# One 2 MB transfer instead of four quarters for the first weight chunk of a two-layer encoder kernel

## The chip, the cores and the metric

The kernel is one program on all 8 cores of one Trainium2 chip. Each core computes 64 of the 512 rows of the result; the cores do not talk to each other. The metric is the device time of the slowest core in microseconds, the median of several runs. Cores 0 to 3 lie on one die and cores 4 to 7 on the other.

## What is computed

The reference has two layers. The first mixes tokens by a gated MLP over chunks of 128 positions, the second by sliding-window attention. Each is followed by a PEER layer, in which every token picks 16 experts for each of 8 heads by product keys and gathers their rows from two tables of 16384 rows. The change touches only the very start of the first layer:

```python
h = rmsnorm(x, mix_norm_g[i])
z = jax.nn.gelu(h @ w_in + b_in)
u, v = z[..., :GMLP_HALF], z[..., GMLP_HALF:]
v = layernorm(v, ln_g, ln_b)
...
y = u * v.reshape(B, S, GMLP_HALF)
return y @ w_out + b_out
```

All is float32, `w_in` is 1024 x 6144 and `w_out` is 3072 x 1024.

## The kernel before

The weights of the first layer come as one stream of 18 chunks, each 128 partitions x 4096 float32 (2 MB): six for the v half of `w_in` (chunks 0 to 5), six for the u half, six for `w_out`. SP issues their transfers in order into four buffers `raw` (lines 332 to 344). Chunk 4 and the later ones wait until the buffer is free, by the semaphore `lo_done`.

A float32 product is made of bf16 products: every chunk is split into a high part (a cast on ScalarE, ACT, `split_hi`, line 513) and a low part (the chunk less its high part, on VectorE, DVE, `split_lo`, line 746). Both go into one of three buffers `wsp`. TensorE (PE) multiplies high by high and low by high for all eight slices of 128 inputs, then high by the chunk's low part (`v_chunk`, line 1194), adds the bias by one more matmul (line 1199), does the same for 64 further tokens (lines 1208 and 1212), and only then frees the `wsp` buffer (`split_used`).

The bias matmul reads two bf16 tiles, `bias_rows` and `bias_pick`. GpSimd (POOL) makes them in `bias_pieces`: after the three small transfers of `in_v_bias` (line 411) have landed it runs twice through lines 389, 391 and 394, then 396, 399, 402 and 404, one after the other. `bias_pick` of line 404 is the last.

Chunk 0 is special. SP loads it in four quarters of 128 x 1024, with a semaphore for each: `quarter_loaded0` to `quarter_loaded2`, and `raw_loaded[0]` for the fourth. ACT (`first_norm`, lines 523 to 538) casts the normed, turned input `hTf` to bf16 in two halves (line 533) and casts two quarters behind each half (`first_quarter`, line 521); last it casts the 64 further tokens (line 538). DVE takes the low parts of the input (lines 770 and 773) behind the casts and then the low part of chunk 0. PE's first matmuls wait for one quarter's cast each.

After its three first chunks ACT takes chunk 3 (`gmlp`, line 543: it needs the transfer of chunk 3 and the `wsp` buffer that chunk 0 used), and only behind that the two gelu activations of chunk 0 (lines 547 and 550). PE's third chunk writes the PSUM bank that they read, so `v_chunk(2)` waits for them (line 1180).

```python
for half in range(2):
    act.wait_ge(sem("hTf_ready"), half + 1)
    nc.scalar.copy(hT[0][:, 4 * half:4 * half + 4, :], hTf[:, 4 * half:4 * half + 4, :]) \
        .then_inc(sem("hT_hi"), 1)
    first_quarter(2 * half)
    first_quarter(2 * half + 1)
```

Of the kernel before, what the change touches and what calls it, by code (L numbers as in the profile page):

```python
# [37 lines left out]
CH = 4096  # L38
# [3 lines left out]
QUARTERS = 4  # L42
# [3 lines left out]
RAW = 4  # L46
# [22 lines left out]
def build(nc, x_main, x_prev, stream, columns, rows, v_bias, mix_main, mix_prev, b_s, peer_gain, keys,  # L69
          u_table0, v_table0, u_table1, v_table1, qkv_bias, qk_gain, rope, key_mask, sinks, out):  # L70
    u_tables, v_tables = [u_table0, u_table1], [v_table0, v_table1]
    with ExitStack() as ctx:
        def sb(name, shape, dt=F32):
            return ctx.enter_context(nc.sbuf_tensor(name, shape, dt))
# [3 lines left out]
        def sem(name):  # L78
            if name not in sems:
                sems[name] = ctx.enter_context(nc.semaphore(name))  # L80
            return sems[name]
# [4 lines left out]
        raw = [sb(f"raw{b}", [P, CH]) for b in range(RAW)]  # L86
# [134 lines left out]
        raw_loaded = [sem(f"raw_loaded{b}") for b in range(RAW)]  # L221
# [15 lines left out]
        def direct_place(i):  # L237

            b = i % (RAW + WSP)
            if b < RAW:  # L240
                if i >= RAW + WSP:
                    b = (0, 3, 1, 2)[b]
                r = (NSPLIT + b) % RAW
                before = (NSPLIT + b - r) // RAW
                return raw[r], raw_loaded[r], before + i // (RAW + WSP)
            return wsp[b - RAW], wide_loaded[b - RAW], i // (RAW + WSP)
# [45 lines left out]
        def parts(c):  # L292

            w = wsp[c % WSP]
            return [w[:, 0:CH // 2].bitcast(BF16), w[:, CH // 2:CH].bitcast(BF16)]
# [13 lines left out]
        @block.sync  # L309
        def _(sp):  # L310
            def attention_constants():

                sp.wait_ge(sem("dot_done0"), PIECE)
                sp.dma_start(rope_t, rope).then_inc(sem("rope_loaded"), 16)
                sp.dma_start(qkg.rearrange("p s n -> p (s n)"), qk_gain.partition_broadcast(P)) \
                    .then_inc(sem("rope_loaded"), 16)
                for z in range(2):
                    at = slice(OWN * z, OWN * z + OWN)
                    sp.dma_start(rope_h[at, :, :], rope[OWN:P, 2:4, :]).then_inc(sem("rope_loaded"), 16)
                    kv = SLOTS * HD + 2 * HD * z  # L320
                    sp.dma_start(halo_bias[at, :], qkv_bias[z, kv:kv + 2 * HD].partition_broadcast(OWN)) \
                        .then_inc(sem("attn_loaded"), 16)
                    sp.dma_start(bqkv[at, :], qkv_bias[z].partition_broadcast(OWN)).then_inc(sem("attn_loaded"), 16)
                    sp.dma_start(sink[at, :], sinks[z].partition_broadcast(OWN)).then_inc(sem("attn_loaded"), 16)
                sp.wait_ge(sem("mid_ready"), 6)
                for r in range(2):
                    sp.dma_start(mask[HD * r:HD * r + 1, :], key_mask).then_inc(sem("mask_loaded"), 16)
                    sp.dma_start(out_row[OWN * r:OWN * r + 1, :], rows[1:2, 512 * r:512 * r + 512]) \
                        .then_inc(sem("mask_loaded"), 16)
            sp.dma_start(xres[:, :], x_main).then_inc(sem("x_loaded"), 16)  # L330
            sp.dma_start(xe, x_prev).then_inc(sem("xe_loaded"), 16)
            for c in range(NSPLIT):
                if c >= RAW:
                    sp.wait_ge(lo_done, 2 * (c - RAW + 1))
                if c == 0:

                    for q in range(QUARTERS):
                        at = slice(CH // QUARTERS * q, CH // QUARTERS * (q + 1))
                        loaded = sem(f"quarter_loaded{q}") if q < QUARTERS - 1 else raw_loaded[0]
                        sp.dma_start(raw[0][:, at], stream[0, :, at]).then_inc(loaded, 16)  # L340
                else:
                    sp.dma_start(raw[c % RAW][:, :], stream[c]).then_inc(raw_loaded[c % RAW], 16)
                if c == 1:
                    sp.dma_start(spread_row[:, :], b_s).then_inc(sem("bs_loaded"), 16)
            for i in range(RAW + WSP):
                dst, loaded, _n = direct_place(i)
                if i < RAW:
                    sp.wait_ge(lo_done, 2 * (NSPLIT - RAW + i + 1))
                elif i < RAW + WSP - 1:
                    sp.wait_ge(split_used, NSPLIT - WSP + i - RAW + 1)  # L350
                else:
                    sp.wait_ge(sem("gmlp_out"), 2)
                sp.dma_start(dst[:, :], stream[NSPLIT + i]).then_inc(loaded, 16)
            attention_constants()
            sp.wait_ge(sem("q_mm"), PH)
            sp.wait_ge(sem("score_mm"), PH)
            sp.wait_ge(sem("row_added0"), TOPK * PH - 4)
            for i in (D_WO, D_WO + 1, D_Q1, D_Q1 + 1, D_Q1 + 3, D_Q1 + 2):
                dst, loaded, _n = direct_place(i)
                if i == D_WO + 1:  # L360
                    sp.wait_ge(sem("row_added0"), TOPK * PH - 2)
                elif i == D_Q1 + 3:
                    sp.wait_ge(sem("q_proj"), 2)
                elif i == D_Q1 + 2:
                    sp.wait_ge(sem("kv_mm"), 4)
                sp.dma_start(dst[:, :], stream[NSPLIT + i]).then_inc(loaded, 16)
            sp.wait_ge(sem("dot_done0"), 2 * OWN_ROWS)
            sp.dma_start(gain_b[:, :], peer_gain[1].partition_broadcast(P)).then_inc(sem("gain_loaded1"), 16)
            sp.wait_ge(sem("out_ready"), 1)
            for half in range(2):  # L370
                sp.dma_start(out[:, 512 * half:512 * half + 512], x2c[OWN * half:OWN * half + OWN, :]) \
                    .then_inc(sem("out_stored"), 16)
            sp.wait_ge(sem("out_stored"), 32)
# [129 lines left out]
        def _(act):  # L503
# [9 lines left out]
                    nc.scalar.copy(parts(c)[0][:, at], raw[c % RAW][:, at]).then_inc(hi_done, 1)  # L513

            def first_quarter(q):
                if q < QUARTERS - 1:
                    act.wait_ge(sem(f"quarter_loaded{q}"), 16)
                else:
                    act.wait_ge(raw_loaded[0], 16)
                at = slice(CH // QUARTERS * q, CH // QUARTERS * (q + 1))  # L520
                nc.scalar.copy(parts(0)[0][:, at], raw[0][:, at]).then_inc(hi_done, 1)  # L521

            def first_norm():
                act.wait_ge(sem("epsilon_ready"), 1)
                link(nc.scalar.activation(root[:, 7:8], epsilon[:, 0:1], ACT.Sqrt))
                for n, (rows_, src, col) in enumerate(((P, xres[:, :], 0), (OWN, xe, 1))):
                    act.wait_ge(sem("x_loaded" if n == 0 else "xe_loaded"), 16)
                    link(nc.scalar.activation(junk[0:rows_, :], src, ACT.Square, accum_out=ss[0:rows_, col:col + 1]))
                    nc.scalar.activation(root[0:rows_, col:col + 1], ss[0:rows_, col:col + 1], ACT.Sqrt, scale=1.0 / D,
                                         bias=epsilon[0:rows_, 0:1]).then_inc(sem("root_ready"), 1)  # L530
# [6 lines that stand above are left out]
                act.wait_ge(sem("hTf_ready"), 3)  # L537
                nc.scalar.copy(heT[0], heTf).then_inc(sem("hT_hi"), 1)
# [1123 lines left out]
```

## Time and profile before

| what | us |
|---|---|
| median of 3 runs | 873.29 |
| lowest and highest of these | 870.61 and 879.49 |
| the profiled execution, a run of its own | 869.02 |
| span of its slowest core (core 5) | 867.3 |
| spans of its 8 cores | 853.1 to 867.3 |

A span runs from the first to the last instruction of one core; the 1.7 us between the span of core 5 and the execution's time lie around it. All times within a profile count from the start of the span of the core that is named. Where no core is named, it is core 5.

### The profile page before, as it was taken

How to read it: one execution, taken by the hardware profiler on the slowest of the kernel's cores; microseconds unless marked ns; L12 is line 12 of the kernel's file. 1: busy time of each engine (PE TensorE's matmuls, PEld its weight loads, DVE VectorE, ACT ScalarE, POOL GpSimd, SP SyncE). 2: the span in 40 equal slices, each digit the busy share in tenths (PEclk: the TensorE clock that was granted, in tenths of full speed). 3: DMA queues.
4: the chain of work that ended last, by engine and by line, in shares of the span. 5: the costliest groups of instructions: out<-in, count | busy, mean ns of one | idle time of the engine just before them, and what ended most of it. 6: DMA issues, size and time to landing. Idle time of an engine off the chain costs nothing.

```text
span 867.3 us, 8230 instructions; the slowest of 8 cores (853.1 to 867.3 us)
## 1 busy us (share of the span) xinstructions
PE 559.6 (65%) x2855; PEld 218.9 (25%) x2855; DVE 495.8 (57%) x1105; ACT 220.9 (25%) x463; POOL 424.5 (49%) x448
## 2 busy tenths in 40 slices
PE   4899999867575354434434389878774555555566
PEld 2457965433221010100000033213342100000111
DVE  4857899486586786868784500201268455453442
ACT  4655855223111201120220042210331202001110
POOL 6211560066576565655665756550027755554550
PEclk9899989988676555555555599999797555555557
DMA  9999959999999999999999999997969999999994
GB/s 270 341 335 322 312 185 312 326 329 309 331 328 338 320 328 326 326 330 321 341 329 323 323 332 325 331 333 259 328 227 315 332 311 322 295 328 314 333 315 180
DMA packets 62258, 270.63 MB, mean 312 GB/s; under 512 B 7395, under 2 KB 7779, under 8 KB 58378
## 3 DMA queue, kind: packets, MB, share of 16 engines
q0 software_dynamic: 55856, 202.76, 71.5%
q1 hardware_dynamic: 6362, 67.36, 23.5%
q8 instruction: 23, 0.38, 0.2%
q14 instruction: 17, 0.14, 0.0%
HBM read 269.83 MB, written 0.26 MB: 311 GB/s over the span
## 4 chain that ended last, share of the span: by engine, by line
DMA 60%; PE 14%; DVE 12%; POOL 8%; issue 5%; ACT 2%; POOLq 0%; DVEq 0%; ACTq 0%
DMA arena<-in_u_table,arena 45%; DMA raw<-in_v_table,arena 7%; DMA arena<-in_v_table,arena 7%; DVE arena L1012 4%; PE mid L1194 3%; POOL arena L472 3%; DVE wsp L746 3%; PE pair L1208 2%; PE acc L1417 2%; POOL raw L482 2%; POOL arena L482 1%; PE bank L1226 1%; PE acc L1260 1%; DMA arena<-in_v_bias 1%; PE bank L1534 1%
## 5 line engine op out<-in xcount | busy, mean ns | idle before, releaser
L472 POOL DMA_INDIRECT arena<-in_u_table,arena x192 | 185.1, 964 | 271.5 <-DVE arena L1012 134.4
L1417 PE MATMUL acc<-raw,arena 128*64 128x512 f32 x424 | 166.1, 872 | 128.4 <-DMA raw<-in_v_table,arena 113.5
L1012 DVE SCALAR_TENSOR_TENSOR arena<-arena,mid 128x1024 f32<-128x1024 f32 x128 | 156.0, 1219 | 127.6 <-DMA arena<-in_u_table,arena 123.8
L1417 PE MATMUL acc<-arena 128*64 128x512 f32 x344 | 135.2, 871 | 105.9 <-DMA arena<-in_v_table,arena 104.8
L482 POOL DMA_INDIRECT raw<-in_v_table,arena x106 | 101.7, 960 | 43.0 <-PE acc L1417 24.6
L679 ACT ACTIVATE arena<-arena 128x4 f32<-128x4 f32 x48 | 9.9, 205 | 405.4 <-DVE arena L1012 405.4
L746 DVE TENSOR_TENSOR wsp<-raw,wsp 128x2048 bf16<-128x2048 f32 x36 | 86.9, 2444 | 21.6 <-ACT wsp L513 21.6
L482 POOL DMA_INDIRECT arena<-in_v_table,arena x86 | 84.0, 977 | 29.0 <-issue 16.6
L1417 PEld LDWEIGHTS acc<-raw,arena 128*64 128x64 f32 x424 | 31.9, 176 | 253.7 <-issue 203.5
L1417 PEld LDWEIGHTS acc<-arena 128*64 128x64 f32 x344 | 25.6, 176 | 203.1 <-issue 175.0
L1012 DVE SCALAR_TENSOR_TENSOR arena<-arena,pair 128x1024 f32<-128x1024 f32 x48 | 58.5, 1218 | 31.4 <-DMA arena<-in_u_table,arena 30.9
L513 ACT CAST wsp<-raw 128x2048 bf16<-128x2048 f32 x34 | 62.9, 1900 | 35.2 <-PE pair L1212 19.1
L669 ACT ACTIVATE arena<-twin,arena 128x64 f32<-128x64 f32 x192 | 54.7, 338 | 62.7 <-PE acc L1417 54.4
L1335 PE MATMUL pair<-raw,arena 128*64 128x256 f32 x320 | 41.1, 415 | 1.2 <-ACT gain_b L654 0.8
L1194 PE MATMUL mid<-wsp,arena 128*128 128x512 bf16 x144 | 38.1, 422 | 4.9 <-ACT wsp L521 1.9
L1260 PE MATMUL acc<-wsp,arena 128*128 128x512 bf16 x144 | 34.7, 401 | 1.2 <-DVE arena L806 0.7
L1226 PE MATMUL bank<-arena,wsp 128*128 128x128 bf16 x576 | 33.0, 219 | 0.1
L1226 PEld LDWEIGHTS bank<-arena,wsp 128*128 128x128 bf16 x576 | 32.3, 98 | 0.9 <-issue 0.3
L1340 PE MATMUL pair<-ident,arena 128*128 128x128 f32 x24 | 6.2, 349 | 39.3 <-ACT arena L614 39.3
L1335 PEld LDWEIGHTS pair<-raw,arena 128*64 128x64 f32 x320 | 24.7, 151 | 19.1 <-issue 10.2
L1012 DVE SCALAR_TENSOR_TENSOR arena<-arena,gain_b 128x1024 f32<-128x1024 f32 x16 | 19.6, 1223 | 9.4 <-DMA arena<-in_u_table,arena 9.3
L447 POOL TENSOR_TENSOR arena<-arena,cols 128x384 f32<-128x384 f32 x8 | 12.3, 1537 | 23.4 <-issue 23.4
(274 smaller groups left out, 603.2 us busy)
## 6 DMA issues: line engine op xcount, KB each, us to landing
raw<-in_stream SPq DMA_DIRECT2D x25, 2048.0 KB, 15.0
wsp<-in_stream SPq DMA_DIRECT2D x5, 2048.0 KB, 20.3
arena<-in_u_table,arena POOLq DMA_INDIRECT x192, 17.8
raw<-in_stream SPq DMA_DIRECT2D x4, 512.0 KB, 10.8
raw<-in_v_table,arena POOLq DMA_INDIRECT x106, 20.4
arena<-in_v_table,arena POOLq DMA_INDIRECT x86, 20.1
xres<-in_x_main SPq DMA_DIRECT2D x1, 512.0 KB, 4.1
arena<-in_mix_main POOLq DMA_DIRECT2D x1, 512.0 KB, 13.2
```

The costliest lines, as they stand in the source:

```text
L472: pool.indirect_dma_start(u_rows[g % U_RING], None, u_tables[layer], bass.IndirectOffsetOnAxis(ap=expert[:, r, k:k + 1], axis=0)) \
L482: pool.indirect_dma_start(v_row(layer, v), None, v_tables[layer], bass.IndirectOffsetOnAxis(ap=expert[:, r, k:k + 1], axis=0)) \
L513: nc.scalar.copy(parts(c)[0][:, at], raw[c % RAW][:, at]).then_inc(hi_done, 1)
L669: nc.scalar.activation(diag[v % DIAGS], twin[:, 0:OWN], ACT.Copy, scale=dots[:, r, k:k + 1]).then_inc(sem("diag_ready" + n), 1)
L746: nc.vector.tensor_tensor(parts(c)[1][:, at], raw[c % RAW][:, at], parts(c)[0][:, at], ALU.subtract).then_inc(lo_done, 1)
L1012: nc.vector.scalar_tensor_tensor(u_rows[g % U_RING], u_rows[g % U_RING], 1.0, x_, ALU.mult, ALU.mult, accum_out=dots[:, r, k:k + 1]).then_ ...
L1194: mm = nc.tensor.matmul(bank, hT[a_][:, k, :], w[b][:, k, :], start=i == 0 and k == 0, stop=False)
L1208: nc.tensor.matmul(bank_e[OWN * z:OWN * z + OWN, 0:256], heT[a_][:, k, :], w[b][:, k, 256 * z:256 * z + 256], start=first and k == 0 and i ...
L1226: mm = nc.tensor.matmul(bank[:, at], w[b][:, k, at], hT[a_][:, k, :], start=k == 0 and i == 0, stop=k == KT - 1 and i == 2)
L1260: mm = nc.tensor.matmul(accs[half], y_T[c % 2][a_][:, f, :], w[b][:, f, 512 * half:512 * half + 512], start=False, stop=c == NOUT - 1 and ...
L1335: mm = nc.tensor.matmul(bank[OWN * z:OWN * z + OWN, 0:256], x_, w[:, k, 256 * z:256 * z + 256], start=k == 0, stop=k == KT - 1)
L1417: mm = nc.tensor.matmul(acc_[OWN * half:OWN * half + OWN, :], diag[v % DIAGS], v_row(layer, v)[:, 512 * half:512 * half + 512], start=laye ...
```

## The change

The four transfers of chunk 0 become one of 2 MB, as all other chunks have it. The four casts of ACT stay and stay in their order, but each of them now waits for the whole chunk.

```diff
             for c in range(NSPLIT):
                 if c >= RAW:
                     sp.wait_ge(lo_done, 2 * (c - RAW + 1))
-                if c == 0:
-
-                    for q in range(QUARTERS):
-                        at = slice(CH // QUARTERS * q, CH // QUARTERS * (q + 1))
-                        loaded = sem(f"quarter_loaded{q}") if q < QUARTERS - 1 else raw_loaded[0]
-                        sp.dma_start(raw[0][:, at], stream[0, :, at]).then_inc(loaded, 16)
-                else:
-                    sp.dma_start(raw[c % RAW][:, :], stream[c]).then_inc(raw_loaded[c % RAW], 16)
+                sp.dma_start(raw[c % RAW][:, :], stream[c]).then_inc(raw_loaded[c % RAW], 16)
...
             def first_quarter(q):
-                if q < QUARTERS - 1:
-                    act.wait_ge(sem(f"quarter_loaded{q}"), 16)
-                else:
-                    act.wait_ge(raw_loaded[0], 16)
+                act.wait_ge(raw_loaded[0], 16)
                 at = slice(CH // QUARTERS * q, CH // QUARTERS * (q + 1))
                 nc.scalar.copy(parts(0)[0][:, at], raw[0][:, at]).then_inc(hi_done, 1)
```

Line numbers behind the first edit are 7 lower in the changed kernel, and 10 lower behind the second. On SP's queue this is the start of the program, from the inputs to the last chunks of the first layer's stream; `-` is the kernel before.

```order
 L330 DMA xres<-in_x_main 128x1024
 L331 DMA arena<-in_x_prev 64x1024
-L340 DMA raw<-in_stream 128x1024 x4
-L342 DMA raw<-in_stream 128x4096
-L344 DMA gain_b<-in_b_s 1x1024
-L342 DMA raw<-in_stream 128x4096 x16
+L335 DMA raw<-in_stream 128x4096 x2
+L337 DMA gain_b<-in_b_s 1x1024
+L335 DMA raw<-in_stream 128x4096 x16
```

Chunk 0 now stands as the first of two whole chunks; the rest of the queue is the same and in the same order. On ACT, these are the casts of the input and of the chunks 0 to 2 before, with the semaphores that each waits for:

```order
L533 CAST arena<-arena 128x512 [waits hTf_ready]
L521 CAST wsp0<-raw0 128x1024 [waits quarter_loaded0]
L521 CAST wsp0<-raw0 128x1024 [waits quarter_loaded1]
L533 CAST arena<-arena 128x512 [waits hTf_ready]
L521 CAST wsp0<-raw0 128x1024 [waits quarter_loaded2]
L521 CAST wsp0<-raw0 128x1024 [waits raw_loaded0]
L538 CAST arena<-arena 128x512 [waits hTf_ready]
L513 CAST wsp1<-raw1 128x2048 [waits raw_loaded1] x2
```

And these are the same casts in the changed kernel:

```order
L523 CAST arena<-arena 128x512 [waits hTf_ready]
L511 CAST wsp0<-raw0 128x1024 [waits raw_loaded0] x2
L523 CAST arena<-arena 128x512 [waits hTf_ready]
L511 CAST wsp0<-raw0 128x1024 [waits raw_loaded0] x2
L528 CAST arena<-arena 128x512 [waits hTf_ready]
L506 CAST wsp1<-raw1 128x2048 [waits raw_loaded1] x2
```

No instruction of ACT has changed its place. What has moved is the wait: the first cast of the chunk now stands behind the whole transfer, and the second cast of the input stands behind two such casts.

## Rows read from the trace of the kernel before

**Rows 1.** Spans and mean granted TensorE clock of four cores.

```profile
core 2: 866.6 us, clock 0.722
...
core 4: 862.4 us, clock 0.726
core 5: 867.3 us, clock 0.719
core 6: 865.4 us, clock 0.725
```

**Rows 2.** Chain that ended last, core 5: start us, us, what.

```profile
3.12 8.98 DMA arena<-in_v_bias
...
12.24 0.61 POOL arena L389
...
19.37 2.55 POOL arena L396
...
24.20 0.20 POOL chunk_at L402
...
24.45 2.77 POOL arena L404
...
27.36 0.37 PE mid L1199
```

**Rows 3.** Timeline, core 5: start us, us, engine, line, what [idle before <-releaser].

```profile
10.98 1.04 ACT L521 CAST wsp<-raw 128x1024 bf16<-128x1024 f32 x1 [0.88 <-DMA raw<-in_stream]
...
15.96 1.04 ACT L521 CAST wsp<-raw 128x1024 bf16<-128x1024 f32 x1 [0.19 <-DMA raw<-in_stream]
...
22.31 3.70 ACT L513 CAST wsp<-raw 128x2048 bf16<-128x2048 f32 x2 [4.79 <-DMA raw<-in_stream]
...
40.48 0.38 ACT L550 ACTIVATE arena<-pair 128x256 f32<-128x256 f32 x1
...
44.46 2.76 PE L1194 MATMUL mid<-wsp,arena 128*128 128x512 bf16 x12
...
177.93 1.07 POOL L472 DMA_INDIRECT arena<-in_u_table,arena  x1 [55.08 <-DVE arena L956]
```

**Rows 4.** Timeline, core 4.

```profile
11.18 1.99 ACT L521 CAST wsp<-raw 128x1024 bf16<-128x1024 f32 x2
...
16.74 5.45 DVE L746 TENSOR_TENSOR wsp<-raw,wsp 128x2048 bf16<-128x2048 f32 x2
...
40.43 5.35 PE L1194 MATMUL mid<-wsp,arena 128*128 128x512 bf16 x24 [2.50 <-ACT arena L550]
...
173.90 1.07 POOL L472 DMA_INDIRECT arena<-in_u_table,arena  x1 [55.07 <-DVE arena L956]
```

**Rows 5.** Timeline, core 1.

```profile
19.40 4.90 DVE L746 TENSOR_TENSOR wsp<-raw,wsp 128x2048 bf16<-128x2048 f32 x2
...
25.11 4.49 DVE L746 TENSOR_TENSOR wsp<-raw,wsp 128x2048 bf16<-128x2048 f32 x2 [0.81 <-ACT wsp L513]
25.38 0.37 PE L1199 MATMUL mid<-arena 18*128 18x512 bf16 x1
...
41.80 5.35 PE L1194 MATMUL mid<-wsp,arena 128*128 128x512 bf16 x24 [2.60 <-ACT arena L550]
```

**Rows 6.** Windows, core 5: busy time (and instructions) by engine, PEclk, DMA share, GB/s.

```profile
28.00:32.00 4.00, 4.00 (x46) 3.34 (x42) 3.05 (x2) 3.69 (x2) 0.00 (x0) 0.57 1.00 324
```

**Rows 7.** Timeline, core 2.

```profile
16.43 1.04 ACT L521 CAST wsp<-raw 128x1024 bf16<-128x1024 f32 x1 [0.21 <-DMA raw<-in_stream]
...
43.99 3.20 PE L1194 MATMUL mid<-wsp,arena 128*128 128x512 bf16 x14
```

**Rows 8.** Timeline, core 6.

```profile
16.91 1.04 ACT L521 CAST wsp<-raw 128x1024 bf16<-128x1024 f32 x1 [0.24 <-DMA raw<-in_stream]
...
43.35 3.83 PE L1194 MATMUL mid<-wsp,arena 128*128 128x512 bf16 x17 [0.16 <-issue]
```

**Rows 9.** DMA issues at 47 to 50 us, core 5: KB each, us to landing.

```profile
arena<-in_mix_main POOLq DMA_DIRECT2D x1, 512.0 KB, 13.2
```

## The prediction

> **What bounds the kernel now.** I read the list of cores first, then the chain of waits, then the timelines of the first 45 us, core by core. The list of cores [rows 1] shows core 5 as the slowest, with cores 2 and 6 close behind, and core 4 some 5 us ahead. The reader is to see that this lead is an early one. On cores 4 and 5 the first expert gather is issued at 173.90 and 177.93 [rows 3, 4], which leaves 862.4 - 173.9 = 688.5 us and 867.3 - 177.9 = 689.4 us for all that follows. So 4.0 of the 4.9 us between the two cores are there before the gathers begin. They are there at the third chunk already: its first matmul starts at 40.43 on core 4 and at 44.46 on core 5, 4.03 us apart. What the change does to the start of the third chunk reaches the end one to one.
>
> Where do the 4 us come from? The chain of core 5 [rows 2] begins with a transfer that the change does not touch, the three small ones of the v bias, which land at 3.12 + 8.98 = 12.10. Then POOL splits the bias, line after line, until 24.45 + 2.77 = 27.22, and PE's bias matmul at 27.36 waited for that. The quarters are not in this chain at all: PE had finished with chunk 0's weights and waited. POOL was slow because DVE subtracted at the same time: line 396 took 2.55 us where line 389, with the same shape, took 0.61 earlier, and line 402 took 0.20 where it met no subtraction.
>
> The wait costs twice. After it PE runs at the lower of its two levels for a while: granted clock 0.57 from 28 to 32 us [rows 6], mostly 1.2 GHz. From the bias matmul to the third chunk core 5 needs 44.46 - 27.36 = 17.10 us. Core 1, which did not wait for POOL, needs 41.80 - 25.38 = 16.42, and of that the last 2.60 are a wait for ACT's gelu [rows 5], so 13.82 us of work. That gelu is a floor for everybody: ACT does it behind the casts of chunk 3, that is, behind a transfer, and on core 5 it ends at 40.48 + 0.38 = 40.86.
>
> **The change part by part.** SP issues one transfer where it issued four. Nobody waits for SP in this stretch; chunk 1 lands when the stream has brought it (22.31, 6.35 us after chunk 0), and I leave that time, and with it the floor of 40.86, as it is. I also let the whole chunk land when the fourth quarter does now, at T0 = 15.96 on core 5, since the same bytes lie ahead of it. Bounds: the last three quarters came in 15.96 - 10.98 = 4.98 us, 1.57 MB at 316 GB/s, and chunk 1 at 2.10 MB / 6.35 us = 330 GB/s. At that pace the three would have come 0.2 us sooner. What the first quarter could save before 10.98 no row shows. I allow 3 us sooner as an estimate, and 1 us later for a last row of the larger transfer that is slow. I take T0 unchanged, the value nearest to the row.
>
> The Trainium skill (DMA: Bandwidth & Descriptors, section "Measured (HBM→SBUF, 128 partitions, SWDGE, issued from GpSimd)") asks for transfers of 1 MiB or more, since smaller ones get less of the bandwidth; by that rule chunk 0 would land sooner. The rows show 316 against 330 GB/s, so in this stream the rule would be worth 0.2 us for the three quarters.
>
> ACT loses the early start. Before, its first cast began at 10.98, now at T0. How long the work behind it takes where nothing interrupts it, core 4 shows [rows 4]: from the first cast at 11.18 (two quarters, the input's second half, two quarters, the further tokens, and DVE's line 773) to DVE's first subtraction at 16.74 are 5.56 us. So the subtraction of chunk 0 begins at 15.96 + 5.56 = 21.52. ACT itself is done a little earlier, still before chunk 1 lands at 22.31. It waited 4.79 us there [rows 3], so the cover is enough. It would be gone if chunk 0 landed more than 1 us later.
>
> The subtraction of a chunk takes 4.49 us where POOL is quiet [rows 5]: it ends at 26.01. From there to the bias matmul are four matmuls; on core 1 the subtraction ends at 19.40 + 4.90 = 24.30 and the bias matmul starts at 25.38, that is 1.08 later. So PE is ready for the bias at 27.09, where it was 27.36. That is the point of the whole case: the late chunk costs nothing on core 5, because PE waited for POOL until then anyway.
>
> And POOL is no longer late. It reaches line 396 at 19.37 as before, 2.15 us ahead of DVE's first subtraction. Lines 396, 399 and 402 alone are 0.61, 0.20 and 0.20 us (line 399 taken like 402, with the same shape), with gaps of about 0.1 us; line 404 starts near 20.7, and even held as long as before (2.77) it ends near 23.5, 3.6 us before PE asks for it.
>
> DVE itself is behind by some microseconds, but the low part of chunk 1 (4.49 us, to about 30.5) is read after chunk 0 and the spread rows, and by chunk 3 DVE waits for ACT again. SP waits for the low part of chunk 0 to reload its buffer; it comes at 26 us, while the chunks 2 and 3 are still on their way, so the stream has no gap.
>
> So PE goes from its last subtraction to the bias matmul without a wait, as on core 1, and I give it core 1's 13.82 us: the third chunk could start at 27.09 + 13.82 = 40.91, right at ACT's floor of 40.86. In all that is T0 + 24.95. Against 44.46 core 5 gains 3.55 us and ends at 863.8. Core 2 has T0 = 16.43, so 41.38 instead of 43.99 [rows 7]: 2.6 us, to 864.0. Core 6 has 16.91, so 41.86 instead of 43.35 [rows 8]: 1.5 us, to 863.9. Core 4 sits on its floor already, as its wait for line 550 shows, and stays at 862.4. The slowest span falls from 867.3 to 864.0, by 3.3 us, and the profiled execution from 869.02 to 865.7. That execution lies 4.3 us under the median of the runs shown, 873.29; on their scale the forecast is 870.0. A measurement of this kernel can tell about 1% (9 us) from no change, so this counts as the same.
>
> **Rivals.** First, the clock does not play along. PE now has nothing to do from the end of its transposes until T0 + 1, longer than before, and if it then runs at 1.2 GHz as in rows 6, it needs core 5's 17.10 us instead of 13.82: 27.09 + 17.10 = 44.19, a gain of 0.3 us, 873.0 us. For it: core 5 runs low there now, right behind an idle PE. Against it: on core 1 the bias matmul comes right behind the last four matmuls, as it now would on core 5, and no low stretch follows. This is also the case in which the change is simply hidden.
>
> Second, the slower side: the bias lands later. Its three small transfers go through POOL's queue beside the stream, whose rows now are 16 KB instead of 4 KB. A transfer of POOL's queue beside 16 KB rows took 13.2 us for 512 KB, eight rows for each of the 16 DMA engines [rows 9]: at most 1.65 us a row. Three small transfers, one row each on an engine, could thus be up to 5 us later; the other end is 0, since they needed 8.98 us beside the 4 KB rows. It decides at about 1.2 us: from there on lines 399, 402 and 404 fall behind the start of DVE's subtractions at 21.52, which then run without a gap, one every 2.25 us, and each line comes out only at the end of one. With line 396 caught too, the four end near 23.8, 26.0, 28.3 and 30.5; line 404 needs some of its own time, so the bias matmul comes near 31.1. With the low clock, 31.1 + 17.1 = 48.2, that is 3.7 us later than now: 877.0 us. Against it: the rows of the input, which stand first in both kernels, are what the bias mostly waits beside.
>
> The Trainium skill (DMA: Bandwidth & Descriptors, section "Queues, rings and completion order") says that each DMA engine takes turns between its queues, a packet at a time; that is the mechanism of this second rival, and it speaks against the change. No row here shows a turn by itself. On POOL and DVE the same skill (SBUF — State Buffer, section "Who interferes with whom") says that whichever of the two starts first holds the ports they share for its whole instruction; the 2.55 and 0.61 us of rows 2 agree.
>
> Third, the chunk lands sooner, up to 3 us. Then ACT's floor moves with the stream, but DVE's subtractions begin sooner too, and POOL is caught as before: the bias matmul stays near 27. With the faster clock some 1.5 us are left beyond the forecast, 868.5 us.
>
> **How the numbers follow.** The forecast (870.0) gets 0.45, the clock (873.0) 0.28, the late bias (877.0) 0.17, the early landing (868.5) 0.10. The runs shown scatter from 2.7 under to 6.2 over their median, which I lay around each case in part: a range from 865 to 878, in which all four lie. Faster or slower by over 1% would need 9 us, which no case gives, only a case together with scatter: 0.04 on either side, 0.92 within.
>
> **What would show it.** Right: on core 5 the first cast near 16, the first subtraction near 21.5, lines 396 to 404 short and done by 24, the bias matmul near 27 with no idle time put down to POOL, and a third chunk that starts near 41 with its wait put down to line 550. Wrong in its core: a bias matmul that still waits for line 404 (late bias), a granted clock near 0.5 around 30 us (the clock), or a first cast well before 15 or after 17.5 us (T0). A first gather later than 178 us on core 5 would make the sign wrong.

## The result and the profile after

| | before | after |
|---|---|---|
| median, us (17 runs each) | 874.11 | 881.44 |
| the profiled execution, us | 869.02 | 879.18 |
| span of its slowest core, us | 867.3 (core 5) | 877.4 (core 2) |

The ratio of after to before is 1.0073, with a 95% interval of 1.0051 to 1.0096, about 6.4 us slower. The medians are over all runs; the ratio leaves out those in which the cores of one die ran for longer at a lower granted clock (one of the 17 after). The change is below the 1% that the prediction called measurable, but its sign is plain, and it is not the forecast one.

In the profiled execution after, core 2 is now the slowest:

```profile
core 2: 877.4 us, clock 0.728
core 5: 876.8 us, clock 0.727
core 7: 861.8 us, clock 0.723
```

The next table has three points of every core's timeline, before and after, in us. The first is the start of POOL's first cast of the bias, which waits for the three small transfers (line 389 before, 382 after).

| core | bias landed | third chunk starts | first gather issued |
|---|---|---|---|
| 0 | 10.75, 15.15 | 40.84, 52.25 | 174.06, 185.72 |
| 1 | 11.52, 14.28 | 41.80, 50.20 | 175.24, 183.66 |
| 2 | 11.39, 15.72 | 43.99, 54.61 | 177.45, 187.85 |
| 3 | 10.88, 14.11 | 44.06, 50.42 | 177.49, 183.90 |
| 4 | 10.68, 14.48 | 40.43, 48.37 | 173.90, 181.59 |
| 5 | 12.24, 13.59 | 44.46, 48.55 | 177.93, 182.00 |
| 6 | 12.08, 15.62 | 43.35, 52.95 | 176.60, 186.45 |
| 7 | 10.95, 13.50 | 45.60, 46.05 | 179.07, 179.51 |

The bias lands 1.4 to 4.4 us later on every core, the third chunk starts 0.5 to 11.4 us later, and the first gather follows the third chunk within 0.3 us. The mean of the eight first gathers goes from 176.5 to 183.8, by 7.3 us, against 6.4 us of time. The loss is made in the first 55 us.

How it is made stands in the timeline of core 5 after (start us, us, engine, line, operation [idle before <-what ended it]); its rows answer to those of [rows 2, 3]:

```profile
13.59 0.60 POOL L382 CAST arena<-arena 18x512 bf16<-18x512 f32 x1 [7.20 <-DMA arena<-in_v_bias]
14.40 1.99 ACT L511 CAST wsp<-raw 128x1024 bf16<-128x1024 f32 x2 [2.71 <-DMA raw<-in_stream]
...
19.97 10.27 DVE L736 TENSOR_TENSOR wsp<-raw,wsp 128x2048 bf16<-128x2048 f32 x4
...
21.13 2.55 POOL L389 CAST arena<-arena 18x512 bf16<-18x512 f32 x1
...
22.43 3.70 ACT L506 CAST wsp<-raw 128x2048 bf16<-128x2048 f32 x2 [3.10 <-DMA raw<-in_stream]
...
23.66 2.23 POOL L392 TENSOR_TENSOR chunk_at<-ident 18x6 f32<-18x6 f32 x1
...
25.89 1.04 PE L1184 MATMUL mid<-wsp,arena 128*128 128x512 bf16 x4 [1.58 <-DVE wsp L736]
25.97 2.12 POOL L395 TENSOR_TENSOR chunk_at<-chunk_at,ident 18x6 f32<-18x6 f32 x1
28.15 2.76 POOL L397 CAST arena<-chunk_at 18x768 bf16<-18x768 f32 x1
...
31.06 0.58 PE L1189 MATMUL mid<-arena 18*128 18x512 bf16 x1 [4.13 <-POOL arena L397]
...
36.50 3.70 ACT L506 CAST wsp<-raw 128x2048 bf16<-128x2048 f32 x2 [4.37 <-PE pair L1202]
...
48.55 5.35 PE L1184 MATMUL mid<-wsp,arena 128*128 128x512 bf16 x24
...
182.00 1.07 POOL L465 DMA_INDIRECT arena<-in_u_table,arena  x1 [55.05 <-DVE arena L946]
```

The reader is to see four lines of POOL (389, 392, 395 and 397; 396, 399, 402 and 404 before) that run beside DVE's subtractions, which have no gap from 19.97 to 30.24. Lines 392 and 395 are 18 x 6 elements, 0.20 us by [rows 2], and take 2.23 and 2.12. PE had nothing left at 25.89 + 1.04 = 26.93 and waits 4.13 us for POOL. ACT's wait at 36.50 is a consequence: the cast of chunk 3 needs the buffer that PE frees only behind the bias matmul.

On core 2 the bias lands later still, and six lines are caught instead of four; its timeline:

```profile
15.72 0.60 POOL L382 CAST arena<-arena 18x512 bf16<-18x512 f32 x1 [8.86 <-DMA arena<-in_v_bias]
...
20.44 4.18 POOL L384 TENSOR_SCALAR arena<-arena,row_at 18x512 bf16<-18x512 bf16 x1
...
20.99 15.08 DVE L736 TENSOR_TENSOR wsp<-raw,wsp 128x2048 bf16<-128x2048 f32 x6
...
24.70 2.20 POOL L387 TENSOR_TENSOR arena<-arena 18x512 f32<-18x512 bf16 x1
...
33.99 2.76 POOL L397 CAST arena<-chunk_at 18x768 bf16<-18x768 f32 x1
...
36.90 0.58 PE L1189 MATMUL mid<-arena 18*128 18x512 bf16 x1 [9.91 <-POOL arena L397]
```

The windows of core 2 tell what PE loses besides the wait (busy time and instructions of PE, PEld, DVE, ACT and POOL, then PEclk, DMA share, GB/s):

```profile
25.00:30.00 5.00, 1.04 (x4) 0.31 (x4) 5.00 (x3) 3.05 (x3) 4.93 (x3) 0.76 0.96 321
30.00:35.00 5.00, 0.00 (x0) 0.00 (x0) 5.00 (x3) 1.84 (x2) 4.86 (x3) 0.50 1.01 351
35.00:40.00 5.00, 3.10 (x27) 2.33 (x29) 1.07 (x1) 0.00 (x0) 1.75 (x1) 0.50 1.00 331
40.00:45.00 5.00, 4.84 (x35) 2.77 (x33) 0.74 (x1) 2.67 (x2) 0.00 (x0) 0.84 1.01 341
```

PE stands still from 30 to 35 us, DVE and POOL are busy all the time, and the granted clock is 0.50 until 40 us, the lower of the two levels. From the bias matmul to the third chunk core 2 needs 54.61 - 36.90 = 17.71 us, where the prediction had 13.82 for a PE that does not wait.

### The profile page after: what moved, and what is told of

Read it like the earlier page. It is cut to its first block and busy times, and to the rows that moved or that the text cites. A ratio compares the mean times of both kernels' runs of the same rounds, so it can differ in the third digit from the quotient of the medians.

```text
span 877.4 us, 8218 instructions; the slowest of 8 cores (861.8 to 877.4 us)
## 1 busy us (share of the span) xinstructions
PE 552.8 (63%) x2846; PEld 219.1 (25%) x2855; DVE 496.1 (57%) x1105; ACT 220.6 (25%) x463; POOL 429.4 (49%) x448
## 5 line engine op out<-in xcount | busy, mean ns | idle before, releaser
L1407 PE MATMUL acc<-raw,arena 128*64 128x512 f32 x424 | 163.0, 863 | 128.6 <-DMA raw<-in_v_table,arena 119.0
L475 POOL DMA_INDIRECT arena<-in_v_table,arena x86 | 82.1, 955 | 33.2 <-issue 20.0
L1002 DVE SCALAR_TENSOR_TENSOR arena<-arena,pair 128x1024 f32<-128x1024 f32 x48 | 58.5, 1219 | 38.4 <-DMA arena<-in_u_table,arena 38.1
L1184 PE MATMUL mid<-wsp,arena 128*128 128x512 bf16 x139 | 35.0, 407 | 9.5 <-ACT wsp L511 6.4
## 6 DMA issues: line engine op xcount, KB each, us to landing
arena<-in_mix_prev POOLq DMA_DIRECT2D x1, 512.0 KB, 14.4
```

The source lines that it names most:

```text
L475: pool.indirect_dma_start(v_row(layer, v), None, v_tables[layer], bass.IndirectOffsetOnAxis(ap=expert[:, r, k:k + 1], axis=0)) \
L1002: nc.vector.scalar_tensor_tensor(u_rows[g % U_RING], u_rows[g % U_RING], 1.0, x_, ALU.mult, ALU.mult, accum_out=dots[:, r, k:k + 1]).then_ ...
L1184: mm = nc.tensor.matmul(bank, hT[a_][:, k, :], w[b][:, k, :], start=i == 0 and k == 0, stop=False)
L1407: mm = nc.tensor.matmul(acc_[OWN * half:OWN * half + OWN, :], diag[v % DIAGS], v_row(layer, v)[:, 512 * half:512 * half + 512], start=laye ...
```

## The experiments

The theory: the three small transfers of the bias, on POOL's queue, land later beside the whole chunk's 16 KB rows; POOL then falls behind the start of DVE's subtractions, and PE waits for the bias. The rivals: the late casts of ACT cost the time; or the larger transfer does; or PE's low clock does, whatever the bias does. The runs were made in two groups, each beside runs of the kernel before on the same chip: the first four beside a median of 871.26 us, the others beside 876.68. Ratios are compared, not times. Each landing is the start of POOL's first cast of the bias, over the eight cores.

**1. The whole chunk, the bias on SP's queue.** The kernel after, but the three transfers of the bias are issued by SP behind the inputs and ahead of the stream.

```diff
             sp.dma_start(xe, x_prev).then_inc(sem("xe_loaded"), 16)
+            for r in range(3):
+                sp.dma_start(bias_rest[NV * r:NV * (r + 1), :], v_bias.rearrange("(c n) -> c n", c=NV)) \
+                    .then_inc(sem("vbias_loaded"), 16)
...
-            for r in range(3):
-                pool.dma_start(bias_rest[NV * r:NV * (r + 1), :], v_bias.rearrange("(c n) -> c n", c=NV)) \
-                    .then_inc(sem("vbias_loaded"), 16)
```

> The changed kernel, but the three small transfers of the v bias go through SP's queue, between the inputs and chunk 0, and no longer through POOL's queue. Theory (late bias): the bias lands near 8 us and POOL has made its tiles before 18 us, ahead of DVE's first subtraction near 20; the bias matmul then waits for no POOL work and starts near T0 + 11.1, about 26 us; the third chunk starts at ACT's floor near 41, the first gather near 174 to 176, ratio to the kernel before 0.993 to 0.998. Rival (the later casts and subtractions themselves cost the time, through DVE or the clock): ratio 1.005 or more, as the changed kernel.

Measured: 866.76 us, ratio 0.9950 (0.9927 to 0.9973). The bias lands at 7.4 to 8.3, and the loss has become a gain. Core 0 of this kernel, whose lines 395, 398 and 400 are 392, 395 and 397 of the kernel after:

```profile
14.54 1.99 ACT L511 CAST wsp<-raw 128x1024 bf16<-128x1024 f32 x2 [3.70 <-DMA raw<-in_stream]
...
15.81 0.20 POOL L395 TENSOR_TENSOR chunk_at<-ident 18x6 f32<-18x6 f32 x1
...
16.09 0.19 POOL L398 TENSOR_TENSOR chunk_at<-chunk_at,ident 18x6 f32<-18x6 f32 x1
...
16.34 0.82 POOL L400 CAST arena<-chunk_at 18x768 bf16<-18x768 f32 x1
...
20.11 13.29 DVE L736 TENSOR_TENSOR wsp<-raw,wsp 128x2048 bf16<-128x2048 f32 x6
...
25.62 0.39 PE L1189 MATMUL mid<-arena 18*128 18x512 bf16 x1
...
39.38 5.35 PE L1184 MATMUL mid<-wsp,arena 128*128 128x512 bf16 x24
```

POOL is done at 17.16, ahead of the first subtraction; the bias matmul comes 11.08 us behind the first cast and the third chunk 13.76 us behind it, as the prediction had it (11.1 and 13.82). The granted clock is 1.00 in each window from 25 to 50 us on this core, though PE had waited 4.92 us for the chunk's first cast. On the other cores the bias matmul comes just as soon behind the first cast, but three of them have a low stretch: on cores 1, 5 and 6 the granted clock falls to between 0.66 and 0.84 in a window of 5 us between 30 and 40 us, and the third chunk comes 15.45 us behind the bias matmul. On core 1:

```profile
31.86 7.04 PE L1184 MATMUL mid<-wsp,arena 128*128 128x512 bf16 x24
```

This kernel has the late casts, the larger transfer and on three cores a low clock, and it is faster than the kernel before. So none of the three by itself makes the change slow.

**2. Quarters, the bias on SP's queue.** The kernel before with the edit of 1.

> The kernel before (quarters) with the bias on SP's queue as in the run above. Theory: POOL's tiles are ready before 18 us on every core, the bias matmul starts near 24 to 25.5, the third chunk at ACT's floor near 41 on every core, so no core has its first gather after 176; ratio 0.993 to 0.998, and within 0.2% of the run above, since the floor takes away what the quarters give. Rival (the quarters are worth their early start once the bias is out of the way): 0.3% or more below the run above.

Measured: 870.21 us, ratio 0.9999 (0.9975 to 1.0023): the expected gain did not come. The bias lands at 6.8 to 9.0 and the bias matmul moves up to 22.7 to 24.8, but the third chunk starts at 39.7 to 41.4, on ACT's floor. Core 0:

```profile
23.74 0.38 PE L1199 MATMUL mid<-arena 18*128 18x512 bf16 x1
...
39.87 0.38 ACT L550 ACTIVATE arena<-pair 128x256 f32<-128x256 f32 x1
...
40.30 7.04 PE L1194 MATMUL mid<-wsp,arena 128*128 128x512 bf16 x24 [2.73 <-ACT arena L550]
```

The windows of the same core:

```profile
35.00:40.00 5.00, 2.57 (x46) 2.18 (x40) 3.90 (x3) 4.97 (x5) 0.00 (x0) 1.00 1.00 351
40.00:45.00 5.00, 4.70 (x14) 1.82 (x15) 3.68 (x4) 5.00 (x6) 0.00 (x0) 0.66 1.03 344
```

PE waits 2.73 us for the gelu, and its next 24 matmuls take 7.04 us where they took 5.35 on cores 1 and 4 [rows 4, 5]: the granted clock falls from 1.00 to 0.66. What an earlier bias gives beyond the floor is idle time. On cores 0, 1, 5 and 6 part of it is given back in clock (0.66 to 0.74 from 40 to 45 us); on cores 2 and 4, behind waits of about 3 us, the clock stays at 1.00. Why 1 is faster than 2 by half a per cent this does not settle: their mean first gathers, 174.5 and 174.7, are alike. Over the runs behind the two ratios the median spans of a core differ most on core 5 (863.1 against 867.1 us, the others by under 3).

**3. Quarters, but every cast waits for all four.** The kernel before, with ACT's wait of the kernel after.

```diff
             def first_quarter(q):
-                if q < QUARTERS - 1:
-                    act.wait_ge(sem(f"quarter_loaded{q}"), 16)
-                else:
-                    act.wait_ge(raw_loaded[0], 16)
+                for n in range(QUARTERS - 1):
+                    act.wait_ge(sem(f"quarter_loaded{n}"), 16)
+                act.wait_ge(raw_loaded[0], 16)
```

> The kernel before with its four quarter transfers (4 KB rows), but each of ACT's four casts waits for all four quarters, as in the changed kernel. Theory (it is the 16 KB rows that make the bias late): the bias lands at 10.7 to 12.2 us as before, DVE's first subtraction starts near T0 + 5.56, 20 to 22.5 us, POOL is done near 21 to 25, the bias matmul starts at 26 to 28; ratio 0.996 to 1.002, so this is the forecast of the prediction with its assumption made true. Rival (late casts are the cost): ratio 1.005 or more.

Measured: 869.49 us, ratio 0.9989 (0.9966 to 1.0012). The first cast comes at 14.8 to 17.0, as late as in the kernel after (14.4 to 16.1), and it costs nothing; the bias lands at 10.2 to 12.5, where it landed before. The late start of ACT is not the cause. Core 5:

```profile
10.41 0.60 POOL L389 CAST arena<-arena 18x512 bf16<-18x512 f32 x1 [4.02 <-DMA arena<-in_v_bias]
...
26.93 0.38 PE L1198 MATMUL mid<-arena 18*128 18x512 bf16 x1
...
41.32 5.35 PE L1193 MATMUL mid<-wsp,arena 128*128 128x512 bf16 x24 [0.57 <-ACT arena L549]
```

PE does not wait for POOL here.

**4. Four transfers with rows of 16 KB.** As 3, but each of the four brings 32 partitions with their whole rows.

```diff
-                        at = slice(CH // QUARTERS * q, CH // QUARTERS * (q + 1))
+                        at = slice(P // QUARTERS * q, P // QUARTERS * (q + 1))
...
-                        sp.dma_start(raw[0][:, at], stream[0, :, at]).then_inc(loaded, 16)
+                        sp.dma_start(raw[0][at, :], stream[0, at, :]).then_inc(loaded, 16)
```

> Four transfers as before, but each of 32 partitions with 16 KB rows instead of 128 partitions with 4 KB rows; ACT's casts wait for all four. Theory: it is the row's size, so the bias lands late as in the changed kernel, 13.5 to 15.7 us, and the bias matmul starts at 29 to 37; ratio 1.005 to 1.010. Rival (it is the number of transfers or semaphores): the bias lands at 11 to 12 and the ratio is that of the run above.

Measured: 871.39 us, ratio 1.0006 (0.9980 to 1.0032). Half of the expectation held: the bias lands at 14.0 to 16.0 with four transfers as with one, so the rows' size delays it, not the number of transfers. The trace of core 5 (run 3 first, then run 4) counts 62258 - 58378 = 3880 DMA packets of 8 KB or more in run 3 and 61874 - 57866 = 4008 in this one: each of the chunk's 128 rows is now one packet.

```profile
DMA packets 62258, 270.63 MB, mean 312 GB/s; under 512 B 7395, under 2 KB 7779, under 8 KB 58378
...
DMA packets 61874, 270.63 MB, mean 312 GB/s; under 512 B 7395, under 2 KB 7779, under 8 KB 57866
```

The time did not follow. Core 5 shows why:

```profile
14.31 0.60 POOL L389 CAST arena<-arena 18x512 bf16<-18x512 f32 x1 [7.92 <-DMA arena<-in_v_bias]
...
18.18 1.99 ACT L520 CAST wsp<-raw 128x1024 bf16<-128x1024 f32 x2 [6.97 <-DMA raw<-in_stream]
...
22.36 0.19 POOL L399 TENSOR_TENSOR chunk_at<-ident 18x6 f32<-18x6 f32 x1
...
24.17 13.29 DVE L745 TENSOR_TENSOR wsp<-raw,wsp 128x2048 bf16<-128x2048 f32 x6
...
29.68 0.39 PE L1198 MATMUL mid<-arena 18*128 18x512 bf16 x1
```

Here the chunk itself lands at 17.3 to 18.4, later than in the kernel after (why, no run shows), so the subtractions start late enough for POOL: line 399 is 0.19 us again. What decides is the bias against the first subtraction, not the bias alone.

**5. The whole chunk, `bias_pick` first.** The kernel after, with the lines 392, 395 and 397, which read nothing of the bias, moved ahead of the wait for it. The transfers stay on POOL's queue.

```diff
+                pick = chunk_at[0:3 * NV, :]
+                nc.gpsimd.tensor_tensor(pick, ident[0:3 * NV, 0:NV], ident[0:3 * NV, NV:2 * NV], ALU.add) \
+                    .then_inc(sem("chunk_at"), 1)
...
+                nc.gpsimd.tensor_copy(bias_pick, pick.unsqueeze(2).broadcast_to([3 * NV, NV, P])) \
+                    .then_inc(sem("chunk_at"), 1)
...
                 pool.wait_ge(sem("vbias_loaded"), 16 * 3)
```

> The changed kernel with lines 399, 402 and 404 of the kernel before (the tile bias_pick, which needs only the identity) moved ahead of POOL's wait for the bias; the bias still lands late, through POOL's queue. Theory: lateness costs by what POOL still has to do under DVE's subtractions; with three of the held lines gone the bias matmul starts at 25.5 to 30 us instead of 29 to 37, the third chunk at 40 to 46, ratio 0.996 to 1.002. Rival (the larger rows cost the time elsewhere, not through POOL's chain): ratio stays at 1.005 or more.

Measured: 873.98 us, ratio 0.9971 (0.9950 to 0.9991). The bias lands as late as in the kernel after (13.3 to 16.2), and the loss is gone. On core 5, line 387 is now `bias_pick`, and 397 and 399 are the last two of the split:

```profile
7.01 0.81 POOL L387 CAST arena<-chunk_at 18x768 bf16<-18x768 f32 x1
...
14.77 0.60 POOL L392 CAST arena<-arena 18x512 bf16<-18x512 f32 x1 [6.96 <-DMA arena<-in_v_bias]
...
21.02 3.21 POOL L397 TENSOR_TENSOR arena<-arena 18x512 f32<-18x512 bf16 x1
...
24.30 2.55 POOL L399 CAST arena<-arena 18x512 bf16<-18x512 f32 x1
...
27.42 0.39 PE L1190 MATMUL mid<-arena 18*128 18x512 bf16 x1
```

Two lines are still caught (3.21 and 2.55 us), but the last ends at 26.85, as PE does its last matmuls with the low part, and PE does not wait. The lines of POOL behind the bias are the price, each at about one subtraction.

**6. Quarters, the bias held back.** The kernel before, but POOL issues the transfers of the bias only when the first quarter has landed.

```diff
-            for r in range(3):
-                pool.dma_start(bias_rest[NV * r:NV * (r + 1), :], v_bias.rearrange("(c n) -> c n", c=NV)) \
-                    .then_inc(sem("vbias_loaded"), 16)
...
+            pool.wait_ge(sem("quarter_loaded0"), 16)
+            for r in range(3):
+                pool.dma_start(bias_rest[NV * r:NV * (r + 1), :], v_bias.rearrange("(c n) -> c n", c=NV)) \
+                    .then_inc(sem("vbias_loaded"), 16)
             bias_pieces()
```

> The kernel before with its quarters, but POOL issues the three small transfers of the bias only when the first quarter has landed, so that they land 2 to 5 us later than before with no change to the stream. Theory (lateness alone): the bias lands at 13 to 16 us, POOL meets the subtractions with all its lines, the bias matmul starts at 29 to 37, the third chunk at 45 to 54, the granted clock falls near 0.5 between 30 and 40 us, ratio 1.004 to 1.011. Rival (lateness of the bias is harmless without the larger rows): ratio 0.998 to 1.002.

Measured: 888.02 us, ratio 1.0138 (1.0113 to 1.0164). The sign is the expected one; both the landing, 20.2 to 22.5, and the loss are larger than expected, since the transfers were issued only near 11 us and again took some 10 (core 5: issued from 10.90, landed by 21.16). Without any larger transfer, a late bias alone makes the kernel slow. Core 5:

```profile
21.16 1.89 POOL L389 CAST arena<-arena 18x512 bf16<-18x512 f32 x1 [8.04 <-DMA arena<-in_v_bias]
...
38.54 0.58 PE L1200 MATMUL mid<-arena 18*128 18x512 bf16 x1 [14.87 <-POOL arena L404]
...
55.18 5.14 PE L1195 MATMUL mid<-wsp,arena 128*128 128x512 bf16 x23
```

The third chunk starts 55.18 - 44.46 = 10.72 us later than in the kernel before.

**7 and 8. The floor taken away too.** In 7, the kernel of 2; in 8, the kernel of 1; in both ACT takes the two gelu of chunk 0 ahead of the cast of chunk 3.

```diff
                 for c in range(NV):
-                    split_hi(c + WSP)
+                    if c:
+                        split_hi(c + WSP)
...
                     if c == 0:
+                        split_hi(WSP)
```

> Quarters, bias on SP's queue, and ACT takes the two gelu activations of chunk 0 ahead of the casts of chunk 3, so that the floor of the third chunk no longer hangs on a transfer. Theory: the third chunk starts near 22.8 + 13.8 = 36.6 us with no idle PE and no fall of the clock behind it, the first gather near 170 to 172, ratio 0.990 to 0.996. Rival (the stream of chunks sets the pace anyway): a new wait for a transfer further on, first gather at 173 to 175, ratio 0.996 to 1.000.

> The same with the whole first chunk instead of quarters. Theory: the bias matmul comes at T0 + 11.1, 25 to 27 us, the third chunk at 39 to 41 us, so about as the run with the whole chunk and the bias on SP, ratio 0.993 to 0.997, some 0.2 to 0.3% above the run with quarters. Rival (the stream sets the pace): the same as the run with quarters.

Measured: 870.68 us, ratio 0.9943 (0.9920 to 0.9966), for the quarters, and 872.90 us, 0.9959 (0.9939 to 0.9979), for the whole chunk. In 7 the third chunk no longer waits for the gelu; on core 1:

```profile
33.70 0.38 ACT L551 ACTIVATE arena<-pair 128x256 f32<-128x256 f32 x1
...
36.50 5.35 PE L1195 MATMUL mid<-wsp,arena 128*128 128x512 bf16 x24
```

The clock did not hold as expected: on cores 2, 3, 5, 6 and 7 of run 7 it falls to between 0.66 and 0.83 from 30 to 35 us, and the third chunk starts only at 38.4 to 39.6 there, against 36.5 to 37.0 on the others. Between 7 and 8 no difference is shown, as their intervals overlap. Both beat the kernel before, as 1 and 5 do.

All runs on one line each: the mean of the eight first gathers in the profiled execution against 176.5 of the kernel before, and the change of time by the ratio (ratio less 1, by the median of before on the same chip).

| kernel | first gather, us | by the ratio, us |
|---|---|---|
| after | 183.8, +7.3 | +6.4 |
| 1 whole, bias on SP | 174.5, -2.0 | -4.4 |
| 2 quarters, bias on SP | 174.7, -1.8 | -0.1 |
| 3 quarters, one wait | 175.1, -1.4 | -1.0 |
| 4 quarters of partitions | 177.0, +0.5 | +0.5 |
| 5 whole, pick first | 175.9, -0.6 | -2.5 |
| 6 quarters, bias held | 189.2, +12.7 | +12.1 |
| 7 quarters, bias on SP, gelu first | 171.5, -5.0 | -5.0 |
| 8 whole, bias on SP, gelu first | 173.7, -2.8 | -3.6 |

Each ratio is uncertain by about 2 us, and each first gather is from a single execution. Within that, what the first stretch gains or loses reaches the end, over a range of 17 us; run 1 gains 2.4 us more than its first gather shows.

## Why the prediction was wrong

**The step that failed** is the sentence on POOL: "It reaches line 396 at 19.37 as before, 2.15 us ahead of DVE's first subtraction." On core 5 the same line, 389 now, starts at 21.13, and the first subtraction at 19.97: 1.16 us behind instead of 2.15 ahead. Of these 3.31 us, 1.76 are POOL's: the bias landed 1.35 us later, and the lines up to there took 0.41 us more. The other 1.55 are DVE's, as the chunk landed sooner than forecast (first subtraction 19.97, not 21.52). The prediction left the landing of the bias where it was because the bias was seen to wait beside the inputs. Runs 3 and 4 show what it waits beside: 10.2 to 12.5 with rows of 4 KB, 14.0 to 16.0 with rows of 16 KB, the inputs being the same. The signs that the prediction had named for this came: the bias matmul waits for the line of `bias_pick` (404 before, 397 now), the granted clock is 0.50 from 30 to 35 us, and the first gather of core 5 comes at 182.00, later than 178.

**The other steps held, one of them by luck.** Run 3, in which the casts wait for the whole chunk and the bias lands as before, is the prediction with this one step made true: on core 5 the bias matmul starts at 26.93 and the third chunk at 41.32, against the 27.09 and 40.91 that it gave for a chunk landing 0.1 us later, and the time is that of the kernel before within the interval.
- The chunk's landing, core 5: 14.40 against 15.96, inside the bounds of 3 us sooner and 1 later. Chunk 1 at 22.43 against 22.31.
- From the first cast to the first subtraction: 19.97 - 14.40 = 5.57 us against 5.56.
- The subtractions: 2.57 us each beside POOL (10.27 for four) where the step had 2.25 for a quiet POOL. PE was ready for the bias at 26.93 against 27.09 only because the sooner landing made up for it; that is the luck.
- From the bias matmul to the third chunk: 13.82 us for a PE that did not wait; run 1 has 13.76 on core 0, and up to 15.45 on the cores where the clock fell. In the kernel after PE did wait, and it is 17.49 on core 5, at a granted clock of 0.50 from 30 to 35 us.
- The third chunk reaches the end one to one as far as the first gather: core 2 +10.62 and +10.40 us, core 5 +4.09 and +4.07. From there to the end core 2 needs 877.4 - 187.85 = 689.5 us, where it needed 866.6 - 177.45 = 689.2. Core 5 needs 694.8 against 689.4 in this one execution; over the cores of all these kernels that stretch scatters from 679 to 699, and what the 5.4 us come from no run shows.

**The rivals.** The second one, the late bias, is what happened, and its times for core 5 were near: bias matmul 31.1 against 31.06, third chunk 48.2 against 48.55. That they are so near is again luck: the first subtraction came 1.55 us sooner than it had assumed, and each of the four took 0.32 us longer. Its bound on the lateness, up to 5 us, held (1.4 to 4.4). It had been given a chance of 0.17, and its price of 877.0 us was too low. That price was taken from one execution of core 5, on which the bias had been the latest of all; it is not always so, as in run 3, with the same transfers, core 5 is the second of the eight to have its bias. In the profiled execution after, the bias came only 1.4 us later on core 5, which cost 4.1 us at the first gather; on core 2 it came 4.3 us later, which cost 10.4, and core 2 was the slowest. In the 16 runs behind the ratio, though, core 5 is the slowest in ten and core 2 in two, and the median span of core 5 is 877.6 us, near the 876.8 of the profile, which is 9.5 us above its span before. So the price was too low for core 5 as well, and the part beyond the first gather stays open. The range ended at 878 because it rested on this price, and 881.44 lies above it.

The first rival, a low clock without a wait for the bias, exists but does not decide. In the windows of 5 us between 25 and 40 us the clock falls below 1.00 on three cores of run 1 (0.66 to 0.96) and two of run 3 (0.74 to 0.92), with no wait for the bias, and from the bias matmul to the third chunk they need 15.45 us, 1.7 us more than core 0 of run 1. Neither kernel is slower than the kernel before. The early landing came true in part, and hurt.

Of the rules that the prediction weighed, the runs agree with that of the Trainium skill (DMA: Bandwidth & Descriptors, section "Queues, rings and completion order"), by which each DMA engine takes turns between its queues: 4 KB against 16 KB rows on one queue moved the small transfers on another by about 3.5 us, though no run shows a single turn. The Trainium skill's other rule (the same page, section "Measured (HBM→SBUF, 128 partitions, SWDGE, issued from GpSimd)"), that larger transfers get more of the bandwidth, agrees in its direction: chunk 0 landed 0.0 to 2.5 us sooner on the seven cores (all but core 4) whose trace before shows its landing. The kernel became slower all the same.

## What to carry to other kernels

Before making a transfer larger, list the small transfers that other queues have under way beside it, and ask on each core how much slack their readers have: here 3 us of lateness in three transfers of 12 KB each cost 6 us. Work that needs nothing from a transfer (here `bias_pick`) belongs ahead of the wait for it, and a short chain on POOL is cheap only where DVE is not yet running long operations without a gap. When a rival has a mechanism with a place and a price, price it on every core and from more than one execution, not on the core that is slowest in one profile.

## What the runs showed of the hardware

- Beside DVE's subtractions a POOL instruction takes about one of them, however small it is: 2.12 to 2.23 us for 18 x 6 elements that take 0.20 alone, and 4.18 us for line 384 on core 2, which took 1.56 on core 5 where it met no subtraction. DVE pays too: 2.51 us for a subtraction (15.08 for six, core 2 after) where a quiet POOL leaves 2.22 (13.29 for six, run 1).
- Three transfers of 12 KB each landed about 3.5 us earlier from SP's queue, behind the inputs, than from POOL's, with the stream in quarters on both sides (6.8 to 9.0 in run 2, 10.2 to 12.5 in run 3).
- An idle PE does not always lose its clock, and a PE with only short waits does not always keep it. On core 0 of run 1 it waited 4.92 us ahead of the first chunk, and the windows behind stayed at 1.00; a wait of 2.73 us on core 0 of run 2 was followed by 0.66, one of 2.60 us on core 1 of the kernel before [rows 5] by 1.00. On core 1 of run 1, 24 matmuls took 7.04 us instead of 5.35, though PE had waited at most 1.17 us at a time since the chunk's first matmul. What tells these apart the runs don't show.
